# A transformer mixer's input products as three products of high and low parts, and one weight load moved in the queue

### Which function is being tuned?

```python
for l in range(DEPTH):                       # DEPTH = 2
    mod = cond @ w_ada[l] + b_ada[l]         # 6 x 1024 values
    shift1, scale1, gate1, shift2, scale2, gate2 = split(mod, 6)
    h = x * (1 + scale1) + shift1
    p = h @ w_in[l]                          # q 512, kv 256, u 512, v 512, gates 2 x 1024
    ...                                      # attention, spatial gating, gates
    x = layer_norm(ALPHA * x + gate1 * y)
    h = x * (1 + scale2) + shift2
    x = layer_norm(ALPHA * x + gate2 * moe_ffn(h))
```

### Which lines change?

The modulation writes `hT` twice, once in float32 and once rounded to fp32r (`hT_high`); VectorE forms the rest, `hT_low`. ScalarE copies each of the four weight chunks to a rounded high part, VectorE subtracts it and leaves the rest in the slot. TensorE then forms three fp32r products (high by high, low by high, high by rest) in place of each float32 product. The first chunk's copy for the second layer is made at the end of the first layer. In `stream`, `in` 3 changes places with `ada` 9. The high parts lie in parts of the arena and of `ringB` that are unused then; `sel` moves to `hid_high`.

```diff
-        stream += [("in", 0), ("ada", 8), ("in", 1), ("in", 2), ("ada", 9), ("in", 3), ("in", 4), ("ada", 4),
+        stream += [("in", 0), ("ada", 8), ("in", 1), ("in", 2), ("in", 3), ("ada", 9), ("in", 4), ("ada", 4),
...
# TensorE
+                pe.wait_ge(first_high, l + 1)
                 for b in range(4):
                     banks.evacuated(pe, ("xT", b))
-                for c, name in enumerate(("q", "kv", "u", "v")):
...
+                for m, lo, hi in wide:
+                    for k in range(DT):
+                        mm(ps_of[m][:, :], parts_of(hT_high[:, k, lo:hi]), parts_of(high_q[:, k, :]),
+                           start=(k == 0), stop=False)
+                pe.wait_ge(h_low, 4)
...
+                pe.wait_ge(in_low, 1)
...
+                for c, name in ((1, "kv"), (2, "u"), (3, "v")):
+                    w, high = in_chunk(c), in_highs[c]
+                    width = w.shape[2]
+                    pe.wait_ge(in_low, c + 1)
+                    for m, lo, hi in wide:
                         ps = banks.claim(pe, (name, m))
                         for k in range(DT):
-                            last = mm(ps[:, 0:width], hT[:, k, m * P:(m + 1) * P], w[:, k, 0:width],
-                                      start=(k == 0), stop=(k == DT - 1))
+                            for x, (hx, wx) in enumerate(((hT_high, high), (hT_low, high), (hT_high, w))):
+                                last = mm(ps[:, 0:width], parts_of(hx[:, k, lo:hi]), parts_of(wx[:, k, :]),
+                                          start=(k == 0 and x == 0), stop=(k == DT - 1 and x == 2))
                         banks.fill(last, (name, m))
...
# ScalarE
+            def mod_in(bank):
+                ps = banks.read(act, ("xT", bank))
+                for t in range(2):
+                    j = 2 * bank + t
+                    for dst in (hT[:, j, :], parts_of(hT_high[:, j, :])):
+                        last = f(dst, ps[:, t * S:(t + 1) * S], ACT.Identity,
+                                 bias=mod[:, j:j + 1], scale=modp1[:, DT + j:DT + j + 1])
+                banks.free(last, ("xT", bank))
+            def first_up(l):
+                a_filled(act, a_first, l)
+                f(parts_of(high_q), in_chunk(0), ACT.Copy).then_inc(first_high, 1)
+            def in_up(c):
+                a_filled(act, a_in[c], l)
+                if c == 3:
+                    banks.read(act, ("q", 1))
+                f(parts_of(in_highs[c]), in_chunk(c), ACT.Copy).then_inc(in_high, 1)
...
                     take(("ada rows", 0), ada_rows, lambda ps: ps[:, :])
+                    first_up(0)
                 act.wait_ge(early_mod, l + 1)
                 for b in range(2):
-                    modulate("xT", b, 0, DT)
+                    mod_in(b)
+                for c in (1, 2):
+                    in_up(c)
                 for m in range(MT):
                     take(("q", m), p_tok[:, m, 0:QW], lambda ps: ps[:, :])
+                in_up(3)
...
                 if l + 1 < DEPTH:
                     take(("ada rows", l + 1), ada_rows, lambda ps: ps[:, :])
+                    act.wait_ge(y_room, 1)
+                    first_up(l + 1)
...
# VectorE: banks 2 and 3 are modulated twice likewise; then
+                for b in range(4):
+                    banks.evacuated(dve, ("xT", b))
+                    two = slice(2 * b, 2 * b + 2)
+                    tt(parts_of(hT_low[:, two, :]), hT[:, two, :], parts_of.value(hT_high[:, two, :]), ALU.subtract
+                       ).then_inc(h_low, 1)
+                dve.wait_ge(first_high, l + 1)
+                for c in range(4):
+                    if c:
+                        dve.wait_ge(in_high, c)
+                    tt(parts_of(in_chunk(c)), in_chunk(c), parts_of.value(in_highs[c]), ALU.subtract).then_inc(in_low, 1)
```

More of the change, by code:

```diff
@@ L167, in __call__ @@
     def __call__(self, ap):
+        last = ap.offset + sum((n - 1) * stride for stride, n in list(ap.ap)[1:])
         for lo, n, twin in self.twins[ap.name]:
-            if lo <= ap.offset < lo + n:
+            if lo <= ap.offset and last < lo + n:
                 return bass.AP(twin, ap.offset - lo, [(n, P)] + list(ap.ap)[1:])
@@ L259, in first_block @@
         fetched = arena[:, 4608:7680].rearrange("p (b k q) -> p b k q", b=3, k=DT)
-        sel = parts_of.part("sel", arena, arena_at, 7680, 768).rearrange("p (b m s) -> p b m s", b=3, m=MT)
+        sel = hid_high[:, :, :].rearrange("p a b -> p (a b)")[:, 0:768].rearrange("p (b m s) -> p b m s", b=3, m=MT)
+        high_q = parts_of.part("high_q", arena, arena_at, 6144, 4096).rearrange("p (k c) -> p k c", k=DT)
+        high_kv = parts_of.part("high_kv", arena, arena_at, 12544, 2048).rearrange("p (k c) -> p k c", k=DT)
+        high_u = ringB[:, 2:4, :].rearrange("p a (k c) -> p (a k) c", k=4)
+        in_highs = [high_q, high_kv, high_u, high_q]
+        hT_high, hT_low = [ringB[:, n, :].rearrange("p (k s) -> p k s", k=DT) for n in range(2)]
         y_tok = arena[:, 8448:11520].rearrange("p (b n c) -> p b n c", b=3, n=2)
@@ L286, in first_block @@
                  "std_ready", "x_ready", "codes_ready", "dve_steps", "rows_landed", "h_stored", "h_rows_dve",
-                 "mask_ready", "places_ready", "spilled", "columns_ready", "chosen_ready", "shared_hidden", "shared_done", "sel_ready",
+                 "mask_ready", "h_low", "in_high", "in_low", "places_ready", "spilled", "columns_ready", "chosen_ready", "shared_hidden", "shared_done", "sel_ready",
                  "silu_ready", "row_ready", "y_room", "y_gated", "y_summed", "arrived"]
@@ L312, in first_block @@
         ada_used, cond_ready, early_mod = each["ada_used"], kept("cond_ready"), kept("early_mod")
+        first_high = kept("first_high")
+        h_low, in_high, in_low = each["h_low"], each["in_high"], each["in_low"]
         ada_landed, in_ahead = [kept(f"ada{c}") for c in range(4)], kept("in_ahead")
@@ L460, in a_filled, with in_chunk @@
                 eng.wait_ge(a_landed[n % A_SLOTS], 32 * a_count(n))
+        def in_chunk(c):
+            return rows8(slotA(a_in[c]))[:, :, 0:2 * KVW if c == 1 else 512]
         def leave(eng, l):
@@ L880, in tensor @@
                     early_ada(0)
+                pe.wait_ge(first_high, l + 1)
                 for b in range(4):
                     banks.evacuated(pe, ("xT", b))
-                for c, name in enumerate(("q", "kv", "u", "v")):
[L886 to L889, removed]
+                wide = [(m, m * P, (m + 1) * P) for m in range(MT)]
+                ps_of = [banks.claim(pe, ("q", m)) for m in range(MT)]
+                for m, lo, hi in wide:
[4 more added lines that the diff above has]
+                for m, lo, hi in wide:
+                    for k in range(DT):
+                        mm(ps_of[m][:, :], parts_of(hT_low[:, k, lo:hi]), parts_of(high_q[:, k, :]),
+                           start=False, stop=False)
+                pe.wait_ge(in_low, 1)
+                for m, lo, hi in wide:
+                    for k in range(DT):
+                        last = mm(ps_of[m][:, :], parts_of(hT_high[:, k, lo:hi]), parts_of(in_chunk(0)[:, k, :]),
+                                  start=False, stop=(k == DT - 1))
+                    banks.fill(last, ("q", m))
+                for c, name in ((1, "kv"), (2, "u"), (3, "v")):
+                    w, high = in_chunk(c), in_highs[c]
+                    width = w.shape[2]
+                    pe.wait_ge(in_low, c + 1)
+                    for m, lo, hi in wide:
                         ps = banks.claim(pe, (name, m))
                         for k in range(DT):
-                            last = mm(ps[:, 0:width], hT[:, k, m * P:(m + 1) * P], w[:, k, 0:width],
-                                      start=(k == 0), stop=(k == DT - 1))
+                            for x, (hx, wx) in enumerate(((hT_high, high), (hT_low, high), (hT_high, w))):
+                                last = mm(ps[:, 0:width], parts_of(hx[:, k, lo:hi]), parts_of(wx[:, k, :]),
+                                          start=(k == 0 and x == 0), stop=(k == DT - 1 and x == 2))
                         banks.fill(last, (name, m))
@@ L1323, in vector @@
                 for b in range(2, 4):
-                    modulate("xT", b, 0, DT)
+                    ps = banks.read(dve, ("xT", b))
+                    for t in range(2):
+                        j = 2 * b + t
+                        for dst in (hT[:, j, :], parts_of(hT_high[:, j, :])):
+                            last = ts(dst, ps[:, t * S:(t + 1) * S], modp1[:, DT + j:DT + j + 1],
+                                      mod[:, j:j + 1], ALU.mult, ALU.add)
+                    banks.free(last, ("xT", b))
+                for b in range(4):
[8 more added lines that the diff above has]
+                    tt(parts_of(in_chunk(c)), in_chunk(c), parts_of.value(in_highs[c]), ALU.subtract).then_inc(in_low, 1)
                 NH = QH + KVH
```

### What does the profiler show before the change?

One profiled execution on the slowest core, in us unless ns is written; L12 is line 12 of the kernel. 1 busy time (PEld: TensorE's weight loads), 2 busy tenths in 40 slices (PEclk: granted clock), 3 DMA queues, 4 the chain that ended last, 5 costly groups with the idle time before them and its releaser, 6 DMA issues.

```text
span 3864.1 us, 45625 instructions
## 1 busy us (share of the span) xinstructions
PE 3420.3 (89%) x18903; PEld 2375.3 (61%) x18903; DVE 1657.2 (43%) x2757; ACT 829.2 (21%) x1160; POOL 598.9 (15%) x556
## 2 busy tenths in 40 slices
PE   7888999998978899999498969787989987878799
PEld 3755343332566343333298858775989885878498
DVE  2424233334433333332555465543545455554354
ACT  1301111110130111111233422211333343211132
POOL 5401333331630233333100000000000000000000
PEclk9988999999979999999799979898999998889899
DMA  8545999998744899999653310013555431000452
GB/s 279 213 185 221 394 387 388 386 379 332 251 177 154 339 386 380 381 382 390 251 197 129 126 44 1 23 49 115 196 169 179 160 126 44 1 23 17 147 176 97
DMA packets 305399, 799.21 MB, mean 207 GB/s; under 512 B 57030, under 2 KB 155868, under 8 KB 251308
## 3 DMA queue, kind: packets, MB, share of 16 engines
q1 hardware_dynamic: 245804, 727.16, 49.9%
q0 software_dynamic: 58848, 67.05, 5.2%
q10 hardware_dynamic: 544, 2.10, 0.1%
HBM read 989.01 MB, written 53.48 MB: 270 GB/s over the span
## 4 chain that ended last, share of the span: by engine, by line
PE 81%; DVE 10%; DMA 4%; ACT 2%; issue 2%; POOL 1%; SPq 0%; DVEq 0%; POOLq 0%; ACTq 0%
PE f_bank L810 17%; PE s_bank L2088 13%; PE f_bank L831 7%; PE s_bank L2125 6%; PE f_bank L771 4%; PE s_bank L2075 3%; PE s_bank L2280 2%; PE s_bank L2168 2%; DMA f_ringA<-in_w_up 2%; PE f_bank L791 2%; PE s_bank L2295 2%; PE s_bank L2156 2%; PE f_bank L892 2%; PE s_bank L2391 2%; PE f_bank L980 2%; PE s_bank L2290 2%
## 5 line engine op out<-in xcount | busy, mean ns | idle before, releaser
L810 PE MATMUL f_bank<-f_ringA,f_arena 128*64 128x512 f32 x3072 | 687.7, 600 | 22.4 <-DMA f_ringA<-in_w_up,f_chosen 12.9
L810 PEld LDWEIGHTS f_bank<-f_ringA,f_arena 128*64 128x64 f32 x3072 | 218.1, 138 | 410.3 <-issue 409.1
L2088 PE MATMUL s_bank<-s_hT_high_parts,s_highA_parts 128*128 128x256 f32 x1408 | 402.7, 286 | 25.9 <-DVE s_hT_parts L2637 25.9
L2088 PE MATMUL s_bank<-s_hT_parts,s_highA_parts 128*128 128x256 f32 x1408 | 402.2, 286 | 0.0
L2088 PE MATMUL s_bank<-s_hT_high_parts,s_ringA_parts 128*128 128x256 f32 x1408 | 401.9, 285 | 0.0
L831 PE MATMUL f_bank<-f_ringB,f_arena 128*64 128x512 f32 x1536 | 348.0, 595 | 5.1 <-DMA f_ringB<-in_w_down 3.0
L1587 DVE TENSOR_TENSOR f_arena<-f_arena,f_bank 128x256 f32<-128x256 f32 x96 | 58.6, 610 | 601.9 <-ACT f_arena L1196 601.9
L2088 PEld LDWEIGHTS s_bank<-s_hT_high_parts,s_highA_parts 128*128 128x128 f32 x1408 | 274.1, 195 | 28.5 <-issue 27.1
L1115 ACT ACTIVATE f_arena<-f_bank 128x512 f32<-128x512 f32 (+1 forms) x266 | 144.7, 583 | 630.2 <-PE f_bank L791 358.3
L2088 PEld LDWEIGHTS s_bank<-s_hT_parts,s_highA_parts 128*128 128x128 f32 x1408 | 274.2, 195 | 1.4
L2088 PEld LDWEIGHTS s_bank<-s_hT_high_parts,s_ringA_parts 128*128 128x128 f32 x1408 | 274.0, 195 | 0.0
(11 more groups left out here) (420 smaller groups left out, 5821.7 us busy)
## 6 DMA issues: line engine op xcount, KB each, us to landing
f_ringA<-in_w_gate SPq DMA_DIRECT2D x128, 1024.0 KB, 10.2
f_ringA<-in_w_up SPq DMA_DIRECT2D x128, 1024.0 KB, 12.7
f_ringB<-in_w_down SPq DMA_DIRECT2D x128, 1024.0 KB, 13.2
s_ringA<-in_ffn_in SPq DMA_DIRECT2D x88, 1024.0 KB, 7.7
f_ringA<-in_w_ada SPq DMA_DIRECT2D x46, 1024.0 KB, 9.1
s_arena<-in_ffn_out SPq DMA_DIRECT2D x44, 1024.0 KB, 6.6
s_ringA<-in_w_in SPq DMA_DIRECT2D x40, 1024.0 KB, 6.3
f_ringA<-in_w_in SPq DMA_DIRECT2D x28, 1024.0 KB, 9.7
```

The lines of the kernel that those rows point to most:

```text
L810: last = mm(ps[j * CAP:(j + 1) * CAP, :].rearrange("p (h c) -> p h c", h=2), picked[:, b % 2, k, j * CAP:(j + 1) * CAP], gu[j][:, :, k, :] ...
L2088: last = mm(ps[:, t * S:(t + 1) * S], parts_of(wx[:, k, cs_]), parts_of(hx[:, k, :]), start=(k == 0 and x == 0), stop=(k == DT - 1 and x = ...
```

### What were the times without the change?

| | |
|---|---|
| time, median of 3 | 3863.15 us (3858.05 to 3863.97) |
| the profiled execution's own time | 3866.04 us |
| its span | 3864.1 us |
| TensorE busy | 3420.3 us (89%) |
| VectorE busy | 1657.2 us (43%) |
| ScalarE busy | 829.2 us (21%) |
| granted TensorE clock, mean | 0.924 |

### What was expected?

The prediction took TensorE to bound the first layer's products and v's late weights to delay the second's. Its sum was 3863 - 21 gained + 4 given back = 3846 us, range 3834 to 3858.

### Did it help?

New time over old: 1.0025, so close to no change.

The changed kernel takes 3868.71 us (median of 19 runs, 3860.77 to 3883.51) beside 3859.92 us of the kernel before on the same chips (19 runs, 3854.55 to 3865.74). The ratio is 1.0025, with a 95% interval of 1.0017 to 1.0034: slower by a quarter of a per cent, where 3846 us had been forecast.

The account below looks back on a forecast made before the run.

Parts of the forecast that it names:

- The cheaper products: First block's four products (q, kv, u, v) as fp32r: 37.4 us a layer in place of 51.11, 13.7 less.
- The splits hidden behind the products: Copies and subtractions mostly hide behind the products; first layer's start 4 us later; gains 10 us there, about 11 in second.
- What is given back: `in` 4 for the gates queues behind `ada` 9, which waits for GpSimd's sum: 4 to 5 us lost, mostly second layer.
- The way to slower that was named: Copies, subtractions (12.7 + 15.6 us a layer) largely uncovered, VectorE's late q and k stalling attention: 3875 us; any slower 0.09.
- The moved load: Second layer: v's weights come when q is done, not at 1013.6, and v ends near 1018 to 1019.

### Why was the prediction wrong?

The main cause of the slower time is contention between VectorE and GpSimd. The change adds four subtractions to a layer on VectorE, each with both inputs in SBUF, and they run while GpSimd sums the condition chunk `ada` 8. That sum grew from 22.6 to 38.3 us in the first layer and from 24.3 to 35.2 us in the second. The next load of the queue, `ada` 9, waits for the sum's slot in the ring, so chunk `in` 4, the gates' weights, queued behind it, came late, and TensorE waited 5.65 and 7.30 us for it. With the second input of VectorE's four operations taken from PSUM, same size and place of the output, the sum fell to 23.7 us, both waits were gone and the kernel took 3840.9 us, 0.9952 of before (some 6.7 us of that because other numbers gathered fewer expert weights). With the subtractions kept and GpSimd's sum cut to two of its eight terms, it took 3841.4 us, of which about the same share is due to gathering.

Step by step:

- The cheaper products: three fp32r products for each float32 product were put at 37.4 us a layer in place of 51.1. At the upper clock the price nearly held: the v products' 48 records took 11.2 us (82.36 to 93.56), 0.23 us each where 0.22 was taken. But the 51.1 us held a slow start (granted clock 0.57 from 47.47 to 54.00 us), and the 37.4 us, priced from a long stage of the second block, held none, though the new products start as slowly (0.55 from 51.49 to 57.50 us, and 6.43 us for the first 16 records). So they took 42.1 us in the first layer, and the 13.7 us saved were counted too high.
- The splits hidden behind the products: nearly so in the first layer. TensorE started at 51.49 us, the 4 us later that were forecast, and waited only 0.51 us for a split, that of v. The products ended at 93.56 us where 88 was forecast, for the reason just given: about 2.5 us by the slow start, about 1.5 us by 0.23 in place of 0.22 us a record. In the second layer TensorE started 1.8 us later after the transposes than before and waited 4.15 us for the splits of kv and u; the products ended 8.6 us sooner than before, where 11 was forecast, and the new order of loads with float32 products gives the same 8.6 us there: the cheaper products added nothing in that layer. So 13.6 us were gained where 21 were counted.
- What is given back: this is the step that failed. It was put at 4 to 5 us, "mostly in the second layer", with the remark that the subtractions "may slow that sum". The way was right and the size was not: the 4 to 5 us had no measured number behind them, and the sum was 15.7 and 10.9 us longer. The waits came to 12.95 us, the lower clock after them to 5.1 us more (16.78 and 16.30 us for 64 records against 13.98 and 13.98), 18 us together, so the 13.6 us were more than used up by the end of the gates' first 64 records (+4.6 us over both layers). The trace of before held a sign of it: GpSimd's first operation on `ada` 9 took 2.54 us (72.12 to 74.66) beside a pair of VectorE operations with their inputs in SBUF (71.76 to 73.32), where the same operation on `ada` 8 took 1.57.
- The way to slower that was named, copies and subtractions uncovered and attention stalled by VectorE, is not what happened: VectorE's q and k work ended 4 us later in the first layer (96.6 against 92.6 us), and no wait of TensorE for it stands in the trace.
- The moved load was taken only together with the products. Alone it gives 3850.8 us, 0.9981 of before; the products alone, in the old order of loads, cost 3880.7 us, 1.0061. The products without the hold, and without the 6.7 us of gathering, would come to about 3847.6 us, an estimate from the run with the input from PSUM (3840.9 + 6.7) and close to the 3846 us forecast.

Over both layers the mixer is 11.6 us longer in the profiled executions. Of this 4.6 us are there at the end of the gates' first 64 records. Another 2.0 us come before the gating products; 1.3 of them are waits (0.33 and 0.95 us) for the spatial weights, which VectorE empties from their banks only after it has summed `ada` 5, a chunk that loads behind GpSimd's next sum and is late with it. The remaining 5.0 us lie between the start of the gating products and the transposes ahead of the experts, 167.0 and 165.2 us against 163.5 and 163.7 before, with 3.3 and 1.2 of the difference in its first part, which holds the attention. There the same TensorE work runs at a lower clock: in the first layer, before and after (us; busy time of each engine; PEclk, third from the end, 0.75 and 0.72):

```profile
129.96:222.72 92.76, 73.21 (x314) 55.38 (x313) 32.11 (x62) 30.73 (x62) 36.33 (x26) 0.75 0.51 188
```

```profile
134.25:230.30 96.05, 76.37 (x314) 57.56 (x313) 33.41 (x62) 30.43 (x61) 44.02 (x32) 0.72 0.54 196
```

With the input from PSUM the whole stretch took 163.1 and 162.0 us (0.76 in that part of the first layer), with the short sum 166.8 and 159.4 (0.72). So it does not go with the late load, and why the clock falls out so differently is left open.

### What carries over to other kernels?

Before work is put on VectorE, look at what GpSimd does in the same stretch and who waits for it: operations with two SBUF inputs can hold GpSimd off for as long as they last (here 6.29 us for an operation of 1.56), and if GpSimd's result frees a buffer, the delay travels through the load queue to an engine that has no part in either. When loads go through a ring in a fixed order, ask of each which release it now stands behind, and price that release under the new load, not by its old duration. A faster stage whose next stage waits for data gives the gain back, and a little more through the clock (here 13.6 us gained, 12.95 lost in waits and 5.1 by the clock). Loading `in` 4 ahead of `ada` 9 was not run; its own slot came free when kv's products ended, at 71 us in the first layer.

### What did the runs show of the hardware?

In the changed kernel GpSimd was held over two VectorE subtractions that followed each other closely: its operation that began at 59.79 us ended at 67.53, through one that ended at 61.84 and one that ended at 66.17. So it did not get in between these two. It did get in behind the first subtraction, which ended at 58.54 us: its operation of 5.08 us ended at 59.70, while the second subtraction, begun at 58.46, was still open and took a microsecond longer for it. VectorE was thus held too: that subtraction, of the kv chunk, took 3.38 us and the last one 5.41 us, where the same two take 2.28 and 4.43 us with GpSimd's sum cut short and GpSimd idle beside them. With one input of VectorE's operations in PSUM, neither engine slowed the other by more than a few per cent in this stretch (sum 23.7 us against 22.6 before the change, operations 4.42 us).
